# Output projection chunks in other raw places, the prefix state in four steps, two chunks ahead of the decay sums

### Which function is being tuned?

```python
proj = jnp.einsum('btd,de->bte', h, w_in)                 # 2048 -> 5904
...
mix = jnp.concatenate([out_a, out_b, out_c], axis=-1)     # 768 + 512 + 768 = 2048
x = x + jnp.einsum('btm,md->btd', mix, w_o)               # 16 chunks of 128 rows of w_o
h2 = rmsnorm(x, norm2_g)
f = jax.nn.silu(jnp.einsum('btd,df->btf', h2, w_ffn_gate)) * jnp.einsum('btd,df->btf', h2, w_ffn_up)
x = x + jnp.einsum('btf,fd->btd', f, w_ffn_down)          # 3 x 44 chunks of 1 MB
```

### Which lines change?

- Raw places: o0 to o7 go into places that f0 to f10 take over (f4, f8 and f9 take the places of other tensors), o8 to o13 go into places 14 to 19, in the split places' memory, and o14 and o15 into 4 and 3. The splits of f0, f1 and f2 now follow o9, o11 and o13 instead of o6, o8 and o10. The order of the loads follows.
- The prefix state's 16 matmuls are taken by key tile in four steps, each after its tile's decay, instead of by head after all four.
- o0 and o1 come before the decay sums, instead of after the first and the second pair; the later ones are spread anew. The own scores go to PSUM bank 3 instead of 4, and the products after them don't wait for the mask.
- ScalarE and VectorE split f2 later than f0 and f1.

```diff
-RAW_O = (20, 13, 5, 6, 10, 14, 15, 16, 17, 18, 19, 4, 12, 3, 7, 8)
-RAW_FF = (11, 6, 10, 21, 9, 22, 4, 20, 13, 5, 12, 3, 7, 8)
-
-SPLIT_AFTER = (6, 8, 10)
+RAW_O = (20, 13, 5, 6, 10, 12, 7, 8, 14, 15, 16, 17, 18, 19, 4, 3)
+RAW_FF = (6, 11, 10, 12, 7, 21, 9, 8, 22, 20, 13, 4, 3, 5)
+
+SPLIT_AFTER = (9, 11, 13)
@@ sync
-            for i in (N_IN + 4, N_IN + 12, N_IN - 5, N_IN + 1, N_IN - 4, N_IN - 3, N_IN - 2, N_IN + 2, N_IN + 3, N_IN - 1, N_IN + 14, N_IN + 15,
-                      N_IN + 5, N_IN + 6, N_IN + 11, N_IN + 13, *range(N_IN + 7, N_IN + 11), *range(N_FFN0, N_CHUNKS)):
+            for i in (N_IN + 4, N_IN + 5, N_IN - 5, N_IN + 1, N_IN - 4, N_IN - 3, N_IN - 2, N_IN + 2, N_IN + 3, N_IN - 1, N_IN + 6, N_IN + 7,
+                      N_IN + 8, N_IN + 9, N_IN + 14, N_IN + 15, *range(N_IN + 10, N_IN + 14), *range(N_FFN0, N_CHUNKS)):
@@ tensor
+            def prefix_state(t):
+
+                pe.wait_ge(kp_done, t + 1)
+                n = PRE_ROWS[t]
+                for h in range(HC):
+                    mm = pe.matmul(head(6, h)[0:DK], kc[0:n, t, DK * h:DK * h + DK], vc[0:n, t, DV * h:DV * h + DV],
+                                   start=t == 0 and h % 2 == 0, stop=t == 3, skip_group_check=True)
+                if t == 3:
+                    mm.then_inc(s_mm, 1)
+
+            pe.wait_ge(vc_ev, 8)
+            o_chunks(0)
+            o_chunks(1)
             pe.wait_ge(g_done, 3)
             pe.wait_ge(a_done, 2)
             pe.wait_ge(z_ev, 5)
             suffix_sums(0, 5)
             suffix_sums(1, 4)
-            pe.wait_ge(vc_ev, 8)
-            o_chunks(0)
+            o_chunks(2)
+            pe.wait_ge(vc_ev, 10)
+            pe.wait_ge(dec_ev, 5)
             next_sums(2, 5)
+            prefix_state(0)
             next_sums(3, 4)
-            o_chunks(1)
+            prefix_state(1)
             own_sums()
-            pe.wait_ge(vc_ev, 10)
-
-            pe.wait_ge(dec_ev, 5)
-            pe.wait_ge(kp_done, 4)
-            for h in range(HC):
-                for t in range(4):
-                    n = PRE_ROWS[t]
-                    mm = pe.matmul(head(6, h)[0:DK], kc[0:n, t, DK * h:DK * h + DK], vc[0:n, t, DV * h:DV * h + DV], start=t == 0, stop=t == 3)
-            mm.then_inc(s_mm, 1)
+            o_chunks(3)
+            prefix_state(2)
+            prefix_state(3)
             own_turn()
-            o_chunks(2)
+            o_chunks(4)
...
+            pe.wait_ge(own_ev, 3)
             for h in range(HC):
-                mm = pe.matmul(psum[0:MINE, 4, MINE * h:MINE * h + MINE], qkT[0:DK, 1, h, :], qkT[0:DK, 0, h, :], start=True, stop=True)
+                mm = pe.matmul(psum[0:MINE, 3, MINE * h:MINE * h + MINE], qkT[0:DK, 1, h, :], qkT[0:DK, 0, h, :], start=True, stop=True)
             mm.then_inc(am_mm, 1)
-            o_chunks(3)
-            pe.wait_ge(am_done, 1)
             chunk_products(0, 4)
-            o_chunks(4)
+            o_chunks(5)
...
             chunk_products(1, 4)
             chunk_products(2, 6)
-            o_chunks(5)
+            pe.wait_ge(pl_sc, 1)
+            o_chunks(6)
...
             mm.then_inc(o_mm, 1)
-            pe.wait_ge(pl_sc, 1)
-            o_chunks(6, 7)
+            o_chunks(7)
             o_chunks_back(8)
@@ scalar
-            split_high(act, N_FFN0 + 2)
+            split_high(act, N_FFN0 + 1)
 
             for q in range(4):
+                if q == 2:
+                    split_high(act, N_FFN0 + 2)
                 act.wait_ge(n2, q + 1)
@@ vector
-            split_low(dve, N_FFN0 + 2)
+            split_low(dve, N_FFN0 + 1)
...
+            split_low(dve, N_FFN0 + 2)
             gained(2)
             gained(3)
```

More of the change, by code:

```diff
@@ L1142, in _ @@
             suffix_sums(1, 4)
-            pe.wait_ge(vc_ev, 8)
-            o_chunks(0)
-            next_sums(2, 5)
-            next_sums(3, 4)
-            o_chunks(1)
-            own_sums()
+            o_chunks(2)
             pe.wait_ge(vc_ev, 10)
             pe.wait_ge(dec_ev, 5)
-            pe.wait_ge(kp_done, 4)
-            for h in range(HC):
-                for t in range(4):
-                    n = PRE_ROWS[t]
-                    mm = pe.matmul(head(6, h)[0:DK], kc[0:n, t, DK * h:DK * h + DK], vc[0:n, t, DV * h:DV * h + DV], start=t == 0, stop=t == 3)
-            mm.then_inc(s_mm, 1)
+            next_sums(2, 5)
+            prefix_state(0)
+            next_sums(3, 4)
+            prefix_state(1)
+            own_sums()
+            o_chunks(3)
+            prefix_state(2)
+            prefix_state(3)
             own_turn()
-            o_chunks(2)
+            o_chunks(4)
             pe.wait_ge(t_ev, 1)
             pe.wait_ge(qk_ev, 2)
+            pe.wait_ge(own_ev, 3)
             for h in range(HC):
-                mm = pe.matmul(psum[0:MINE, 4, MINE * h:MINE * h + MINE], qkT[0:DK, 1, h, :], qkT[0:DK, 0, h, :], start=True, stop=True)
+                mm = pe.matmul(psum[0:MINE, 3, MINE * h:MINE * h + MINE], qkT[0:DK, 1, h, :], qkT[0:DK, 0, h, :], start=True, stop=True)
             mm.then_inc(am_mm, 1)
-            o_chunks(3)
-            pe.wait_ge(am_done, 1)
             chunk_products(0, 4)
-            o_chunks(4)
+            o_chunks(5)
             pe.wait_ge(s_ev, HC)
@@ L1173, in _ @@
             chunk_products(2, 6)
-            o_chunks(5)
+            pe.wait_ge(pl_sc, 1)
+            o_chunks(6)
             pe.wait_ge(s_ev, 2 * HC)
             pe.wait_ge(gla_in, 32)
+            pe.wait_ge(am_done, 1)
             for h in range(HC):
@@ L1701, in _ @@
             dve.copy_predicated(am[0:MINE], C("upto_own", MINE).bitcast(I32).unsqueeze(1).to_broadcast([MINE, HC, MINE]),
-                                psum[0:MINE, 4, 0:HC * MINE].rearrange("p (h t) -> p h t", h=HC)).then_inc(am_done, 1)
+                                psum[0:MINE, 3, 0:HC * MINE].rearrange("p (h t) -> p h t", h=HC)).then_inc(am_done, 1)
             def head(bank, h):
```

### What did one profiled run look like?

The page is one execution under the profiler, slowest core; times in us unless marked ns, Lnnn a source line. Parts: engine busy times, 40 slices in busy tenths (PEclk is TensorE's granted clock), DMA queues, the critical chain, the costliest instruction groups (busy, mean ns, idle before and its releaser), DMA issues.

```text
span 818.7 us, 10228 instructions; the slowest of 8 cores (814.9 to 818.7 us)
## 1 busy us (share of the span) xinstructions
PE 794.3 (97%) x4400; PEld 559.9 (68%) x4400; DVE 485.8 (59%) x388; ACT 422.5 (52%) x367; POOL 31.2 (4%) x49
## 2 busy tenths in 40 slices
PE   5999999999999999999999999999999999999995
PEld 5999989888889778964435666666666665555553
DVE  4773343524333415321266888888888887777785
ACT  5832233414234316232138767777777675666665
POOL 0020000011000110101000000000000000000001
PEclk9999999999999999999999999999999999999998
DMA  8864456365532556999879999999999999999993
GB/s 261 290 194 156 155 180 218 118 212 144 168 107 91 170 170 191 340 285 325 278 238 341 343 345 339 327 341 345 347 327 343 339 347 338 331 341 345 344 327 108
DMA packets 34766, 215.15 MB, mean 263 GB/s; under 512 B 4962, under 2 KB 5012, under 8 KB 15634
## 3 DMA queue, kind: packets, MB, share of 16 engines
q1 hardware_dynamic: 32210, 204.26, 75.1%
q0 software_dynamic: 2224, 9.70, 3.9%
q10 hardware_dynamic: 288, 0.55, 0.3%
HBM read 212.73 MB, written 1.78 MB: 262 GB/s over the span
## 4 chain that ended last, share of the span: by engine, by line
PE 76%; DMA 18%; ACT 3%; DVE 2%; issue 0%; SPq 0%; DVEq 0%; ACTq 0%
PE psum L616 18%; PE psum L618 17%; PE psum L617 17%; PE psum L690 9%; DMA w_raw<-in_w_gate 4%; DMA tab<-in_w_down 4%; DMA general<-in_w_gate 4%; DMA gla_late<-in_w_gate 4%; PE psum L624 4%; PE psum L652 2%; PE psum L631 2%; ACT w_hi L584 1%; DVE w_lo L589 1%; PE psum L861 1%; DMA w_raw<-in_w 1%; PE psum L1156 1%
## 5 line engine op out<-in xcount | busy, mean ns | idle before, releaser
L589 DVE TENSOR_TENSOR w_lo_in<-w_raw,w_hi_in 128x1536 fp32r<-128x1536 f32 (+3 forms) x56 | 92.9, 1666 | 149.7 <-ACT w_hi_in L584 149.4
L584 ACT ACTIVATE w_hi_in<-w_raw 128x1536 fp32r<-128x1536 f32 (+3 forms) x56 | 78.1, 1403 | 139.5 <-PE psum L618 75.8
L616 PE MATMUL psum<-w_hi_in,inputs_split 128*128 128x384 f32 (+4 forms) x432 | 148.6, 344 | 0.0
L617 PE MATMUL psum<-w_hi_in,inputs_split 128*128 128x384 f32 (+4 forms) x432 | 144.5, 335 | 0.0
L618 PE MATMUL psum<-w_lo_in,inputs_split 128*128 128x384 f32 (+4 forms) x432 | 144.4, 335 | 0.0
L616 PEld LDWEIGHTS psum<-w_hi_in,inputs_split 128*128 128x128 f32 (+2 forms) x432 | 76.3, 177 | 19.6 <-issue 17.0
L616 PE MATMUL psum<-w_hi,h_high_part 128*72 128x512 f32 x220 | 87.1, 396 | 1.4 <-DVE w_lo L589 1.3
L618 PE MATMUL psum<-w_lo,h_high_part 128*72 128x512 f32 x220 | 86.6, 394 | 0.0
L617 PE MATMUL psum<-w_hi,h_low_part 128*72 128x512 f32 x220 | 86.5, 393 | 0.0
L618 PEld LDWEIGHTS psum<-w_lo_in,inputs_split 128*128 128x128 f32 (+2 forms) x432 | 76.3, 177 | 2.9
L617 PEld LDWEIGHTS psum<-w_hi_in,inputs_split 128*128 128x128 f32 (+2 forms) x432 | 76.4, 177 | 2.8
(11 more groups left out here) (294 smaller groups left out, 1184.7 us busy)
## 6 DMA issues: line engine op xcount, KB each, us to landing
w_raw<-in_w SPq DMA_DIRECT2D x46, 768.0 KB, 6.7
general<-in_w_gate SPq DMA_DIRECT2D x15, 1024.0 KB, 21.8
general<-in_w_up SPq DMA_DIRECT2D x12, 1024.0 KB, 24.9
general<-in_w_down SPq DMA_DIRECT2D x11, 1024.0 KB, 29.9
w_raw_low_place<-in_w_down SPq DMA_DIRECT2D x9, 1024.0 KB, 33.1
w_raw_high_place<-in_w_up SPq DMA_DIRECT2D x7, 1024.0 KB, 33.8
w_raw_high_place<-in_w_down SPq DMA_DIRECT2D x7, 1024.0 KB, 24.1
w_raw<-in_w_gate SPq DMA_DIRECT2D x6, 1024.0 KB, 26.7
```

The costliest lines, as they stand in the source:

```text
L584: act.activation(w_hi[split_slot(i)][:, x], raw[raw_slot(i)][:, x], ACT.Copy).then_inc(whi_done, 1)
L589: dve.tensor_tensor(w_lo[split_slot(i)][:, x], raw[raw_slot(i)][:, x], w_hi[split_slot(i)][:, x].bitcast(F32), ALU.subtract).then_inc(wlo_ ...
L616: pe.matmul(out, a_hi_, b_hi_, start=first, stop=False, skip_group_check=True)
L617: pe.matmul(out, a_lo_, b_hi_, start=False, stop=False, skip_group_check=True)
```

### How fast was the old version?

| what | value |
|---|---|
| time, median of 3 runs | 821.02 us (819.44 to 883.63) |
| profiled execution's own time | 820.85 us |
| its span on the slowest core | 818.7 us |
| spans of the 8 cores | 814.9 to 818.7 us |
| granted clock, by core | 0.994 to 0.998 |
| PE busy | 794.3 us (97%) |
| HBM read | 212.73 MB, 262 GB/s over the span |

### What was expected?

From 440 us transfers bound the kernel, DMA engines full at 339 GB/s. Filling most of 8.9 us idle, with part given back, puts the stream 4 us ahead at f17's landing, reaching the end whole: 817.0 us, range 813.0 to 821.0.

### Did it help?

Change in run time: -0.28%.

| what | before | after |
|---|---|---|
| time, median of 8 runs | 820.06 us | 817.62 us |
| ratio after to before, 95% interval | | 0.9972 (0.9960 to 0.9985) |
| profiled execution's own time | 820.85 us | 818.88 us |
| its span, slowest core / median of the 8 cores | 818.7 / 816.9 us | 816.7 / 812.9 us |
| first matmul of the feed-forward part | 428.24 us | 428.57 us |

The kernel is faster by 0.28%, about 2.3 us; the difference is small and clear of the noise. A ratio leaves out the executions in which a die fell behind at a lower granted clock, while a median here is over all, so that a ratio need not be the quotient of the medians. The profiled core of before is core 4, that of after is core 2.

What follows compares the result with a forecast made beforehand.

Steps and rivals of the forecast that it cites:

- within 2%: Whole kernel: time stays within 2% of before, chance 0.96; faster or slower by over 2% got 0.02 each.
- the in-order load queue as the cause: Loads before 420 us: DMA engines idle because f2 is issued at 383.11, f8 at 408.83, f9 at 416.98 us.
- The end is set by when the last byte lands: End of kernel: time is won only where the DMA engines stand idle before the last byte lands.
- Which release each load waits for: Load queue: the change moves this, while TensorE should start the feed-forward part when it did; f2 at 371.5 us.
- The size of the idle time: Idle left after the change: about 3 us near 427, 1 near 422 and 439, 3 in short holes before 416.
- the 8.9 us counted before: DMA idle time in three 10 us stretches of the kernel before: 1.4, 2.2 and 5.3 us, to be mostly filled.
- the landing of the eighteenth chunk: Feed-forward load f17: lands at 442.5 against 446.5 us, so the stream is 4 us ahead.
- This reaches the end whole: From f17's landing to the kernel's end: the stream's lead of 4 us is kept in full.
- The strongest way to slower: Late splits of f0 to f2 hold TensorE, f12 to f17 leave the queue dry over 10 us: 824 us.

### Why was the prediction right, and which steps were not?

The time was forecast as 817.0 us, 813 to 821, "within 2%", and 817.62 us was measured, with 820.06 us before (ratio 0.9972, 0.9960 to 0.9985). The direction, the in-order load queue as the cause and most issue times held; which part of the change brings the gain, the account of idle time and the way to the end were partly wrong. That the time came within 0.7 us is partly luck: the gain was 2.3 us and not 4.0, but the kernel before took 820.06 us over 8 executions and not the 821.02 us of 3 from which the forecast started.

The main cause of the measured outcome: the DMA engines, which from 460 us on are full at 339 GB/s and whose last bytes set the end, stand idle for 4.5 us less between 340 and 460 us (10.2 to 5.7 us, median of the cores) and move 37.6 MB there instead of 36.4, a lead of 3.4 us. Most of it lies where the tenth feed-forward chunk (f9), and all behind it in the queue, waited for the twelfth output chunk: it used to go out at 416.98 us and goes out at 408.20 us, with two more right behind it, and the 4.7 us idle in 410 to 420 us are gone on the median core. With the raw places changed alone the kernel took 821.04 us beside 823.55 us, ratio 0.9968 (0.9952 to 0.9985), as much as the whole change; with TensorE's order changed alone it took 823.07 us, ratio 0.9995 (0.9982 to 1.0007), and moved 36.4 MB as before. So the new raw places, with the load order and splits that go with them, bring the gain. That the tenth chunk's earlier release carries it among them is read from the traces; no run changed that place alone.

- "The end is set by when the last byte lands": right at full clock. On core 4 the last chunk's split comes 4.5 us earlier and the span falls by 4.5 us, and in the changed kernel the span ends 12.0 to 12.2 us after this split on seven of eight cores. Between 500 and 700 us the stream moves 337 to 342 GB/s on each of the eight cores, before and after. The Trainium skill, page "HBM Reference", section "Specifications (TRN2)", states an effective rate of about 358 GB/s for a core while both cores of a pair stream. The measured rate lies some 5% below.
- "Which release each load waits for" moves: right. Issue times forecast from old durations were 371.5, 403, 409, 416, 421, 428 and 432 us for the third, ninth, twelfth, thirteenth, fourteenth, fifteenth and seventeenth chunk, and 372.2, 403.1, 409.2, 416.3, 421.6, 427.8 and 432.3 us were measured on core 2. The eleventh, forecast at 406, followed the tenth at 408.6 us. TensorE began the feed-forward part when it did before, at 427.7 to 429.8 us on the eight cores after and 427.8 to 430.4 us before.
- The tenth chunk was forecast at 403 and came at 408.2 us on core 2, 404.7 to 408.8 us on all. It waits for the stores of the two GLA states, and the store that took 5.0 us before (3.7 to 5.1 us by core) took 9.3 us (6.8 to 9.3 us). On core 2 this leaves a hole of 1.7 us in 400 to 410 us. With the old places, before and with TensorE's order changed alone, no load goes out within 4 us of this store, and it takes 3.5 to 5.1 us on every core; with the new places a load goes out within 0.2 us of it, and it takes 6.8 to 9.3 us. The Trainium skill, page "DMA: Bandwidth & Descriptors", section "Queues, rings and completion order", says that each DMA engine takes turns between its queues packet by packet. The longer landing beside a load agrees, though no run moved a load and nothing else.
- The size of the idle time: forecast as about 8 us left over (3 us before 416, 1 near 422, 3 near 427, 1 near 439). Measured, median of the cores, from 380 to 460 us, are 4.7 us: 1.3 before 410, 1.8 in 420 to 430, 0.8 and 0.4 behind it. Set against the 8.9 us counted before, 8 us left over would give a gain of 1 us, not the 4 us that the prediction took from the landing of the eighteenth chunk (442.5 against 446.5 us). Of these 446.5 is no landing of that chunk: it landed at 449.6 us before and 442.7 us after on core 4, and at 448.8 and 444.3 us on the median core. So the forecast lead of 4 us is near the measured 4.5 us, in part by luck.
- "This reaches the end whole": the step that failed in size. The forecast gain was 4.0 us and the measured one 2.3 us. Part of the lead goes at once: from 440 to 460 us the changed kernel moves 308 to 332 GB/s by core against 339 to 346 before, why is open, and by 460 us it is 3.4 us ahead instead of 4.5. The last chunk's split then starts 3.0 us earlier on the median core. The spans of the profiled executions differ by 4.0 us on the median core but by 2.0 us on the slowest. On core 2, the slowest of after, the lead was 2.9 us, and 1.3 us of that were lost: TensorE waited 2.14 us for a chunk, ran at 1.2 GHz for 3 us and then worked without a pause to its last product, and ScalarE waited 1.35 us for its last sums, where core 4 waited 0.38. This is one core of one execution. Over 7 executions of the changed kernel the slowest core stands a median 2.3 us above the median core, so the metric doesn't follow the median core alone.
- That TensorE's new order adds to the gain was assumed: the prediction counts the third chunk (f2) at 371.5 instead of 383 us. The runs show no such share: changed alone, the order gave 0.9995, and the places alone gave as much as both. The earlier first three chunks fill 1.8 us in 380 to 390 us, but the same order pushes the GLA output products from 400 to 403 or 404 us, and the loads behind them give it back, with the old places in 390 to 420 us. With the new places the whole change has 1.8 us idle in 420 to 430 us where the places alone have 0.4.
- The strongest way to slower, late splits of f0 to f2 that hold TensorE, did not come. The waits of TensorE between 355 and 470 us are 0.9 us after and 0.8 us before, on the profiled cores, and instead of a queue dry for over 10 us the DMA engines stand idle for 2.6 us between 420 and 440 us, by the medians of the cores.

### What carries over to other kernels?

Where one in-order queue feeds a stage that is bound by transfers, sort the places by when they come free: a load whose place is freed late holds back every load behind it, and here the new places alone, which free the tenth chunk from such a wait, were worth as much as the whole change, 0.3%. Count the gain in bytes moved by a fixed time, not in holes of one stretch, since a part that fills one hole (the order here) can open another of the same size. Then check how far the next bound lies: at 2.8 us of TensorE against 3.1 us of loads a chunk, a granted clock of 0.81 to 0.88 in this part already turns the bound round: with the new places alone the kernel took 860.49 us there beside 860.03 us.

### What was not expected of the hardware?

- A store of some 0.3 MB took 6.8 to 9.3 us to land where a 1 MB load was issued within 0.2 us of it, and 3.5 to 5.1 us where none was within 4 us, on eight cores of two kernels each; a place that waits for it is held by that.
- In 440 to 460 us the changed kernel moved 308 to 332 GB/s at a DMA share of 0.93 to 1.00, where the kernel before moved 339 to 346 GB/s: a high share is not yet full throughput.
- One wait of 2.14 us in a stretch that had run at full clock was followed by matmuls 0.43 us apart (1.2 GHz) for 3 us, beginning 1.3 us after work was taken up again.
